# Windowed attention: band scores and masking taken three head steps ahead

### Which function is being tuned?

```python
def sink_attend(q, k_parts, v_parts, masks, sink_g):
    scale = ATT_HD ** -0.5
    for kp, m in zip(k_parts, masks):          # window keys (banded mask), context keys (no mask)
        s = jnp.einsum('bqkgd,bskd->bkgqs', q, kp).astype(F32) * scale
        if m is not None:
            s = jnp.where(m, s, -jnp.inf)
        logits.append(s)
    ...
    p = jax.nn.softmax(jnp.concatenate(logits + [sink_col], axis=-1), axis=-1)
    ...                                        # out = p_window @ v_window + p_context @ v_context
```

### Which lines change?

The window scores of step m + 3 and the context scores of step m + 2 are now issued between the fills of step m's turning. VectorE masks the window scores of step m + 3 in a function of its own, into one of three buffers. The maxima of window, context and sink lie side by side, and one reduction takes the largest of them. The sink's exponential comes after the other four, and gets semaphores of its own.

```diff
-    sm, pr = [k.sb(f"masked{s}", [P, 2, W]) for s in R2], ...
+    sm, pr = [k.sb(f"masked{s}", [P, 2, W]) for s in range(3)], ...
+    mx = k.sb("maxima", [P, PAIRS, 2, 3])
...
-        def scores(m):
-            if m >= 2:
-                pe.wait_ge(p_ready, primed(m - 1))
-            pe.matmul(b[2][:, 0:C], q[u][rows[0], c, :], kc[rows[0], kv, :], ...).then_inc(ctx0_ready, 1)
-            pe.matmul(b[1][:, 0:W], q[u][rows[1], c, :], kw[u][rows[1], :, kv, :], ...)
-            pe.matmul(b[0][:, 0:W], q[u][rows[0], c, :], kw[u][rows[0], :, kv, :], ...)
-            pe.wait_ge(ctx0_ready, primed(m + 1))
-            pe.matmul(b[2][:, C:2 * C], q[u][rows[1], c, :], kc[rows[1], kv, :], ...).then_inc(s_ready, 1)
+        def window(m):
+            if m >= 2:
+                pe.wait_ge(masked, primed(m - 1))
+            for h in (1, 0):
+                mm = pe.matmul(b[h][:, 0:W], q[u][rows[h], c, :], kw[u][rows[h], :, kv, :], start=True, stop=True)
+            mm.then_inc(win_ready, 1)
+        def context(m, h):
+            if h == 0:
+                if m >= 2:
+                    pe.wait_ge(p_ready, primed(m - 1))
+            else:
+                pe.wait_ge(ctx0_ready, primed(m + 1))
+            pe.matmul(b[2][:, h * C:(h + 1) * C], q[u][rows[h], c, :], kc[rows[h], kv, :],
+                      start=True, stop=True).then_inc((ctx0_ready, ctx_ready)[h], 1)
...
         for m in range(M):
             if m + 2 < M:
-                scores(m + 2)
-            turn(m)
+                context(m + 2, 0)
+            turn(m, (0,))
+            if m + 2 < M:
+                context(m + 2, 1)
+            turn(m, (1,))
+            if m + 3 < M:
+                window(m + 3)
+            turn(m, (2,))
             if m % 2:
                 output(m)
...
         def exponentials(m):
             act.wait_ge(max_ready, primed(m + 1))
-            nc.scalar.activation(x["sink_part"][:], x["sink_part"][:], ACT.Exp)
...
             e.then_inc(p_ready, 1)
+            act.wait_ge(sink_ready, primed(m + 1))
+            nc.scalar.activation(x["sink_part"][:], x["sink_part"][:], ACT.Exp).then_inc(sink_done, 1)
...
+        def mask(m):
+            dve.wait_ge(win_ready, primed(m + 1))
+            if m >= 3:
+                dve.wait_ge(p_ready, primed(m - 2))
+            for h in R2:
+                r = V.tensor_tensor_reduce(out=sm[m % 3][:, h, :], in0=b[h][:, 0:W], in1=band[u][:], scale=1.0,
+                                           scalar=-3e38, op0=ALU.add, op1=ALU.max, accum_out=mx[:, c, h, 0:1])
+            r.then_inc(masked, 1)
         def maxima(m):
-            dve.wait_ge(s_ready, primed(m + 1))
-            V.tensor_reduce(x["max_ctx"][:], b[2]..., AX.X, ALU.max)
-            for h in R2:
-                r = V.tensor_tensor_reduce(out=sm[m % 2][:, h, :], ..., accum_out=x["max_win"][:, h:h + 1])
-            st.link(r)
-            st.link(V.tensor_tensor(x["max_ctx"][:], x["max_ctx"][:], x["max_win"][:], ALU.max))
-            st.link(V.tensor_tensor(x["max_ctx"][:], x["max_ctx"][:], sink8[:, heads], ALU.max))
-            st.link(V.tensor_scalar(x["neg_max"][:], x["max_ctx"][:], -SCALE, None, ALU.mult))
-            V.tensor_tensor(x["sink_part"][:], sink[:, heads], x["neg_max"][:], ALU.add).then_inc(max_ready, 1)
+            dve.wait_ge(ctx_ready, primed(m + 1))
+            st.link(V.tensor_reduce(mx[:, c, :, 1], logit_banks(m)[2]..., AX.X, ALU.max))
+            dve.wait_ge(masked, primed(m + 1))
+            st.link(V.tensor_reduce(x["max"][:], mx[:, c, :, :], AX.X, ALU.max))
+            V.tensor_scalar(x["neg_max"][:], x["max"][:], -SCALE, None, ALU.mult).then_inc(max_ready, 1)
+            dve.wait_ge(max_ready, primed(m + 1))
+            V.tensor_tensor(x["sink_part"][:], sink[:, 2 * c:2 * c + 2], x["neg_max"][:], ALU.add).then_inc(sink_ready, 1)
...
         for m in range(M):
             divide(m)                 # now also waits for sink_done
             if m + 2 < M:
                 maxima(m + 2)
+            if m + 3 < M:
+                mask(m + 3)
             dve.wait_ge(turned, primed(3 * m + 3))
             V.tensor_copy(pt[g % 2][:, 4, :, m % 2, :], ...).then_inc(pt_dve, 1)
```

More of the change, by code:

```diff
@@ L2366, in attend @@
     kc, vc = k.sb("k_ctx", [P, KVS, C]), k.sb("v_ctx", [P, CT, KVS * HD])
-    sink, sink8 = k.sb("sink", [P, ATT_H]), k.sb("sink_scaled", [P, ATT_H])
-    sm, pr = [k.sb(f"masked{s}", [P, 2, W]) for s in R2], [k.sb(f"probs{s}", [P, 2, W + C]) for s in R2]
+    sink = k.sb("sink", [P, ATT_H])
+    sm, pr = [k.sb(f"masked{s}", [P, 2, W]) for s in range(3)], [k.sb(f"probs{s}", [P, 2, W + C]) for s in R2]
     pt = [k.sb(f"probsT{s}", [P, 5, 2, 2, P]) for s in R2]
@@ L2371, in attend @@
     ones, dg = k.sb("ones", [P, HD]), [k.sb(f"diag{s}", [P, 2, 2, P]) for s in R2]
-    small = [{n: k.sb(f"{n}{s}", [P, 2]) for n in ("max_win", "max_ctx", "neg_max", "sum_win", "sum_ctx",
-                                                      "sink_part", "den")} for s in R2]
+    small = [{n: k.sb(f"{n}{s}", [P, 2]) for n in ("max", "neg_max", "sum_win", "sum_ctx", "sink_part", "den")} for s in R2]
+    mx = k.sb("maxima", [P, PAIRS, 2, 3])
     ctx_in, vc_in, blk_in = k.sem("ctx_in"), k.sem("vc_in"), [k.sem(f"blk_in{u}") for u in R2]
@@ L2376, in attend @@
     ctx0_ready = k.sem("ctx0_ready")
-    s_ready, max_ready, p_ready, order = k.sem("s_ready"), k.sem("max_ready"), k.sem("p_ready"), k.sem("dve_order")
+    win_ready, ctx_ready, masked = k.sem("win_ready"), k.sem("ctx_ready"), k.sem("masked")
+    max_ready, p_ready, order = k.sem("max_ready"), k.sem("p_ready"), k.sem("dve_order")
+    sink_ready, sink_done = k.sem("sink_ready"), k.sem("sink_done")
     inv_ready, diag_ready, ones_set, sink_set = k.sem("inv_ready"), k.sem("diag_ready"), k.sem("ones_set"), k.sem("sink_set")
@@ L2431, in _, with where, turn @@
         pe.wait_ge(ones_set, primed(1))
-        def scores(m):
+        def where(m):
             block, kv, c = m // PAIRS, (m % PAIRS) // 2, m % PAIRS
-            u, b = block % 2, logit_banks(m)
+            return block, block % 2, kv, c, logit_banks(m), [slice(HD * h, HD * h + HD) for h in R2]
+        def window(m):
+            block, u, kv, c, b, rows = where(m)
             if m >= 2:
-                pe.wait_ge(p_ready, primed(m - 1))
+                pe.wait_ge(masked, primed(m - 1))
             if c == 0:
                 pe.wait_ge(blk_in[u], primed(block // 2 * 48 + 48))
[L2440 to L2443, removed]
-            pe.wait_ge(ctx0_ready, primed(m + 1))
-            pe.matmul(b[2][:, C:2 * C], q[u][rows[1], c, :], kc[rows[1], kv, :], start=True, stop=True).then_inc(s_ready, 1)
-        def turn(m):
-            for r in range(3):
+            for h in (1, 0):
+                mm = pe.matmul(b[h][:, 0:W], q[u][rows[h], c, :], kw[u][rows[h], :, kv, :], start=True, stop=True)
+            mm.then_inc(win_ready, 1)
+        def context(m, h):
+            block, u, kv, c, b, rows = where(m)
+            if h == 0:
+                if m >= 2:
+                    pe.wait_ge(p_ready, primed(m - 1))
+                if c == 0:
+                    pe.wait_ge(blk_in[u], primed(block // 2 * 48 + 48))
+            else:
+                pe.wait_ge(ctx0_ready, primed(m + 1))
+            pe.matmul(b[2][:, h * C:(h + 1) * C], q[u][rows[h], c, :], kc[rows[h], kv, :],
+                      start=True, stop=True).then_inc((ctx0_ready, ctx_ready)[h], 1)
+        def turn(m, some):
+            for r in some:
                 f = fill(m, r)
@@ L2482, in output @@
             mm.then_inc(o_ready, 1)
-        scores(0)
-        scores(1)
+        for m in R2:
+            context(m, 0)
+            window(m)
+            context(m, 1)
+        window(2)
         for m in range(M):
             if m + 2 < M:
-                scores(m + 2)
-            turn(m)
+                context(m + 2, 0)
[6 more added lines that the diff above has]
+            turn(m, (2,))
             if m % 2:
@@ L2497, in exponentials @@
         def exponentials(m):
-            s, x = m % 2, small[m % 2]
+            s, w, x = m % 2, m % 3, small[m % 2]
             b = logit_banks(m)
@@ L2504, in exponentials @@
                 act.wait_ge(inv_ready, primed(m - 1))
-            nc.scalar.activation(x["sink_part"][:], x["sink_part"][:], ACT.Exp)
             for h in R2:
-                nc.scalar.activation(pr[s][:, h, 0:W], sm[s][:, h, :], ACT.Exp, bias=x["neg_max"][:, h:h + 1],
+                nc.scalar.activation(pr[s][:, h, 0:W], sm[w][:, h, :], ACT.Exp, bias=x["neg_max"][:, h:h + 1],
                                      scale=SCALE, accum_out=x["sum_win"][:, h:h + 1])
@@ L2544, in _ @@
         dve.wait_ge(ctx_in, primed(48))
-        V.tensor_scalar(sink8[:], sink[:], 1.0 / SCALE, None, ALU.mult).then_inc(sink_set, 1)
+        V.tensor_scalar(mx[:, :, :, 2], sink[:].rearrange("p (c h) -> p c h", h=2), 1.0 / SCALE, None,
+                        ALU.mult).then_inc(sink_set, 1)
```

(32 more changed lines are left out.)

### Where does the old version spend its time?

One profiled execution on the slowest core, in us unless ns is written; L12 is line 12 of the kernel. 1 busy time (PEld: TensorE's weight loads), 2 busy tenths in 40 slices (PEclk: granted clock), 3 DMA queues, 4 the chain that ended last, 5 costly groups with the idle time before them and its releaser, 6 DMA issues. The chain is left out here.

```text
span 3561.5 us, 51108 instructions
## 1 busy us (share of the span) xinstructions
PE 3002.3 (84%) x18258; PEld 1558.7 (44%) x18259; DVE 1186.3 (33%) x2240; ACT 682.4 (19%) x1551; POOL 322.6 (9%) x373
## 2 busy tenths in 40 slices
PE   3999999799967959999998869788889599789991
PEld 1455555688843433333333334355555333233330
DVE  3324413577763341111110144266643311011115
ACT  2212212111120100000000033266651100000002
POOL 0000000212110000000000023211100000000003
PEclk7999999899988969999999979899999699999995
DMA  7512110322235438778977361121100599796874
GB/s 282 156 52 59 41 35 29 120 73 88 88 143 186 182 161 339 289 313 347 390 298 323 147 203 65 64 99 48 61 20 36 212 389 377 314 392 251 340 288 171
DMA packets 156944, 665.32 MB, mean 187 GB/s; under 512 B 30561, under 2 KB 66817, under 8 KB 126065
## 3 DMA queue, kind: packets, MB, share of 16 engines
q1 hardware_dynamic: 128800, 543.39, 39.8%
q0 software_dynamic: 18496, 66.64, 5.2%
q10 hardware_dynamic: 9488, 53.09, 3.6%
HBM read 593.69 MB, written 69.39 MB: 186 GB/s over the span
## 5 line engine op out<-in xcount | busy, mean ns | idle before, releaser
L1829 PE MATMUL bank<-w,xT 128*64 (+1 forms) x3392 | 750.1, 600 | 61.9 <-DMA w<-in_moe_w 42.5
L512 PE MATMUL bank<-aT,w 128*128 128x512 f32 (+1 forms) x1344 | 487.8, 523 | 6.7 <-DVE short L713 5.9
L1829 PEld LDWEIGHTS bank<-w,xT 128*64 128x64 f32 x3392 | 248.5, 138 | 527.4 <-issue 527.2
L1849 PE MATMUL bank<-w,hT 128*64 (+1 forms) x1696 | 380.6, 602 | 55.7 <-issue 50.4
L512 PEld LDWEIGHTS bank<-aT,w 128*128 128x128 f32 x1344 | 254.9, 191 | 227.7 <-issue 215.9
L1921 DVE TENSOR_TENSOR h<-h,bank 128x512 f32<-128x512 f32 x53 | 36.5, 688 | 779.3 <-PE bank L1829 779.3
L1849 PEld LDWEIGHTS bank<-w,hT 128*64 128x64 f32 x1696 | 122.0, 138 | 278.2 <-issue 278.2
L2168 PE MATMUL bank<-at_w_in,aT 128*128 128x512 f32 x416 | 184.1, 599 | 6.7 <-ACT aT L2214 6.7
L2456 PE MATMUL bank<-eye,probs 128*128 128x128 f32 x640 | 99.0, 286 | 45.3 <-ACT probsT L2522 45.0
L1778 POOL DMA_INDIRECT x<-moe_x,idx_block x55 | 53.5, 972 | 833.3 <-PE bank L1805 831.6
L2168 PEld LDWEIGHTS bank<-at_w_in,aT 128*128 128x128 f32 x416 | 78.6, 192 | 100.3 <-issue 93.0
(11 more groups left out here) (345 smaller groups left out, 3889.9 us busy)
## 6 DMA issues: line engine op xcount, KB each, us to landing
w<-in_moe_w SPq DMA_DIRECT2D x180, 2048.0 KB, 10.6
ada_w<-in_ada_w SPq DMA_DIRECT2D x48, 1024.0 KB, 8.6
moe_y<-y ACTq DMA_DIRECT2D x53, 512.0 KB, 10.4
w<-in_moe_w ACTq DMA_DIRECT2D x12, 2048.0 KB, 30.7
w<-in_ab_w_in SPq DMA_DIRECT2D x28, 512.0 KB, 3.9
moe_y<-zero POOLq DMA_DIRECT2D x1, 8192.0 KB
moe_x<-a SPq DMA_DIRECT2D x13, 512.0 KB, 2.7
at_w_in<-in_at_w_in SPq DMA_DIRECT2D x3, 2048.0 KB
```

The source lines that it names most:

```text
L512: mm = pe.matmul(k.bank[3 * s + n][:, 0:width], w[j][:, c, :], aT[:, c, at:at + width], start=(c == 0), stop=(c == KC - 1))
L1829: mm = pe.matmul(k.bank[UP[half]][u * UNIT:(u + 1) * UNIT, :], xT[:, c, u * UNIT:(u + 1) * UNIT], w13[:, r if u else ds(buf[0], 1), half, ...
L1849: mm = pe.matmul(k.bank[Y[half]][u * UNIT:(u + 1) * UNIT, :], hT[:, c, u * UNIT:(u + 1) * UNIT], w2[:, r if u else ds(buf[0], 1), at:at + ...
```

### What were the times without the change?

| | |
|---|---|
| time, median of 3 runs | 3564.64 us (3562.24 to 3566.88) |
| the profiled execution's own time | 3563.2 us |
| its span | 3561.5 us, mean granted TensorE clock 0.936 |
| PE busy over the span | 3002.3 us (84%) |
| DVE, ACT, POOL busy over the span | 1186.3, 682.4, 322.6 us |
| in 2480 to 2520 us, of 40 us: PE, DVE, ACT busy | 33.84, 25.85, 26.93 us |

### What did the forecast say?

The prediction took TensorE to set the pace of the attention stage, 10.21 us per pair of head steps. About 0.35 us more per pair, 32 times, adds 11 us: 3574 us, range 3558 to 3587.

### What happened to the run time?

Run time went up by 0.75%.

The changed kernel takes 3592.15 us (median of four runs, 3585.76 to 3595.47) against 3565.36 us before: ratio 1.0075, 95% interval 1.006 to 1.009, slower by 26.8 us. The profiled execution took 3591.11 us with a span of 3589.4 us.

What follows compares the result with a forecast made beforehand.

Steps and rivals of the forecast that it cites:

- The wait of 1.30 us for ScalarE goes, because the maxima come earlier: Attention, odd step's last turning: exponentials start earlier, so most of TensorE's 1.30 us wait for ScalarE's copy goes.
- Spreading the scores costs TensorE 0.65 us a step, 1.3 us a pair: Attention, TensorE: context matmuls alone between turnings add 0.65 us per step, 1.3 us per pair, paying back the wait.
- The copy behind the masking holds the output: Attention, odd step: VectorE's copy of the last turning waits for 1.0 us of masking; before, the output waited about 0.3.
- Window scores of the odd step ready near 6.8 us, then 1.0, 0.43, 0.11 and 2.31 us: a pair of 10.6 us: Attention pair: window scores, masking, copy, 0.11 us and output in sequence make 10.6 us, about 0.35 us more per pair.
- Thirty-two equal pairs, 11 us: Attention stage: about 0.35 us more in each of 32 pairs of head steps, 11 us; no other stage changes.
- The other side: lone context matmuls overlap the turnings: Attention: TensorE grows only 0.5 us per pair, copy finishes near 7.4; pair 9.8 us, kernel 3551 us; faster given 0.17.

### Why the kernel became slower, and by more than predicted

The main cause is TensorE's work. Before, the four score matmuls of a head step ran side by side, one head on each half of TensorE's rows, and took 1.38 us up to the first turning. The change put the two context matmuls alone between the turnings, where each takes 0.63 us, and the window pair takes 0.85 us. With the scores put together again and everything else of the change kept, the kernel took 3548.09 us, 44 us below the changed kernel and 17 us below the kernel before; TensorE's work in a pair went from 10.19 us back to 8.72 us. How much of the 0.73 us a step between 2.11 us spread and 1.38 us together is lost overlap, and how much the added changes between scores and turnings, no run separates. The Trainium skill ("TensorE: Matmul & The Clock Gate", Part 3) says that small matmuls on different row groups of the array run concurrently; the trace agrees for two halves of 64 rows, as the first matmuls of the two heads start 0.01 us apart. The Trainium skill (same page, "Why this matters for your kernels") also says that a single matmul of 32 rows takes the time of one of 128 rows; no run here shows that.

The second cause is the copy behind the masking, which made the output wait 0.62 to 0.72 us in every pair.

Point by point:

- *The wait of 1.30 us for ScalarE goes, because the maxima come earlier.* The wait went, but the reason holds for only part of it. In the changed kernel ScalarE's copies, which end the wait, began 6.00 us after the start of a pair against 6.23 us before, while TensorE came to that turning at 6.91 us against 5.55 us: its own added work covered most of the wait. With the scores put together again and the copy put ahead of the masking, TensorE still waited 0.51 us there, so the earlier exponentials by themselves took 0.79 us off the 1.30 us. That is worth having: this kernel takes 3538.79 us, 26 us below before, with a pair of 9.45 us instead of 10.18 us. What the masking ahead, the single reduction and the late sink exponential each give was not tried.
- *Spreading the scores costs TensorE 0.65 us a step, 1.3 us a pair.* The mechanism was right, the size too small, and this is the step that failed first; the equal pairs below are the other. Measured: 1.58 us a pair by TensorE's busy time; a step without waits went from 2.84 to 3.64 us, 0.80 us more. The prices were good and the sum was not: twice 0.46, 0.75 and five times 0.09 make 2.12 us, where the scores took 2.11 us (0.63, 0.63 and 0.85 us from start to start), but 2.12 less 1.38 is 0.74 us, not 0.65. The other 0.07 us a step lie in the turnings, which now stand in three pieces; the prediction had no term for them.
- *The copy behind the masking holds the output.* Right. With the copy put ahead of the masking, and the scores left spread, the kernel took 3570.61 us, 21.5 us less than the changed one, and TensorE was busy for 159.19 of 160 us.
- *Window scores of the odd step ready near 6.8 us, then 1.0, 0.43, 0.11 and 2.31 us: a pair of 10.6 us.* The masking began 7.13 us after the start of the pair (2485.82 to 2492.95); the output came 1.52 us after the masking began, against 1.54 us in the sum, and took 2.31 us as said. So only the first term was off, by 0.3 us, about what the point above lacks in a pair. The terms as they stand give 10.65 us, which is 0.44 us above 10.21, not 0.35: a second slip in the sum. A pair took 10.88 us on the mean, 0.70 us more than before.
- *Thirty-two equal pairs, 11 us.* Not equal: the first two pairs lost 5.3 us, of which 5.0 us lie in the first alone (17.16 us from its first context matmul to the next pair's, 12.13 us before), in which TensorE ran at the lower clock for longer (below). With 20.4 us from the 29 pairs between, this is the stage's 25.7 us. Of the 16 us between the 11 us forecast and the 26.8 us measured, about 10 come from the pair (0.35 us times 29) and about 4.6 from the first two pairs (5.3 less twice 0.35); the total of 3592.15 us lies above the range that ended at 3587 us.
- *The other side: lone context matmuls overlap the turnings.* They did not: 0.63 us stand between a context's start and the next turning in every step seen, and TensorE grew by 1.58 us a pair, not 0.5 us.

### What carries over to other kernels?

Where small matmuls share the array, their neighbours in the instruction order are part of their cost: here spreading the score matmuls added 1.58 us of TensorE work to a pair of steps, as much as all its waits before (1.57 us). The sign is a larger busy time for the same matmuls. Before spreading work to hide a wait, price the spread form on its own, with its changes of operation, from start to start in the trace, and check the subtraction. A wait that disappears is not yet a gain: see whether the engine it waited for came earlier, or the waiting engine later. And when an in-order engine gets new work ahead of time, put it behind the operation that the next engine waits for: the same masking behind the copy instead of ahead of it gave back 0.60 us of a pair's 10.88 us.

### What did the runs show of the hardware that was not expected?

With the scores spread, TensorE stayed at the lower of its two clock levels (0.50, 1.2 GHz) through the whole first pair, though it was busy without a break. The stage rows of the changed kernel (granted clock is the number after the five engines):

```profile
2330.00:2334.00 4.00, 4.00 (x13) 2.01 (x12) 2.29 (x9) 1.03 (x2) 0.00 (x0) 0.50 1.05 387
2334.00:2338.00 4.00, 4.00 (x14) 2.15 (x14) 1.72 (x8) 2.44 (x11) 0.61 (x1) 0.50 0.12 45
2338.00:2342.00 4.00, 4.00 (x16) 1.51 (x18) 1.51 (x6) 1.32 (x4) 0.00 (x0) 0.50 0.00 0
2342.00:2346.00 4.00, 4.00 (x28) 2.35 (x25) 0.90 (x5) 2.31 (x10) 0.61 (x1) 0.96 0.00 0
```

and of the kernel before:

```profile
2326.00:2330.00 4.00, 4.00 (x17) 2.95 (x16) 1.95 (x7) 2.33 (x9) 0.61 (x1) 0.50 1.05 387
2330.00:2334.00 4.00, 3.76 (x21) 2.54 (x20) 2.82 (x11) 3.84 (x12) 0.61 (x1) 0.80 0.72 266
2334.00:2338.00 4.00, 3.34 (x28) 2.07 (x28) 1.24 (x8) 2.69 (x11) 0.00 (x0) 1.00 0.00 0
```

In both kernels TensorE had stood idle for some 4 us just before (until 2326.81 us in the changed one, 2325.61 us in the one before). The kernel before was back at full clock from within the slice of 2330 to 2334 us, the changed one only after 2342 us, about 10 us later. The kernel with spread scores and the copy ahead did the same (0.50 from 2322 to 2334 us, 0.55 in the next slice); the two with the scores together rose as early as the kernel before. From the first score matmul to the context part of the second pair's output the two spread kernels took 35.38 and 34.84 us, the two others 28.75 and 28.06 us, a difference of 6.6 to 6.8 us. At full clock two pairs of the spread kernels are longer by 1.7 us (copy ahead, 0.83 us a pair) or 2.4 us (copy behind the masking, 1.21 us a pair); the rest, an estimate of 4 to 5 us, goes with the clock. What keeps the clock low there was not tried.
